# A decoder step's gate stage rebuilt: outer products on ACT, wide sums on DVE, one-column norm sums, pool branch split early

## The diff under test

- The state of the samples: eight ACT copies with a scale make the outer product of x and B of a piece; DVE adds the whole piece in one operation, multiplies it with C in another and sums in a third. Before, DVE did 8 scaled additions and 8 multiply-and-sum pairs a piece. B and C rows are spread by separate matmuls with separate waits.
- The norm sums: `ysq` is the weight operand and a single column of ones the moving one, 4 small matmuls for each pair of tiles; the sums arrive as columns, and the DVE operations that read a diagonal out go away. There are two square roots for the prompt in place of four.
- The pool branch: its high and low parts go to buffers of their own (`pool_hi`, `pool_lo`), made during the last tiles of the second gate by ACT, DVE and POOL.
- The order: the state's and edges' transposes move inside the first gate tiles, the transposes of y and the norm sums between the halves of tiles; the squares start during the first gate; POOL's order of decays, windows and pair sums is new; the first state loads are issued earlier.
- The projection of y takes its first 1024 rows first, and POOL makes 4 of the 8 low parts of the other half.

```diff
...
+TURN_MID = {2: (0,), 3: (3,), 4: (6,), 5: (9,), 6: (12,), 7: (14,)}
+TURN_END = {2: (1, 2), 3: (4, 5), 4: (7, 8), 5: (10, 11), 6: (13,), 7: (15,)}
+SQUARES = {4: (0, 1), 5: (2, 3), 6: (4, 5), 7: (6, 7), 9: (8, 9), 11: (10, 11), 12: (12, 13), 13: (14, 15)}
+POOL_HI = {12: (0, 1), 13: (2, 3, 4), 14: (5, 6, 7)}
+POOL_LO_DVE = 2
+Y_LO_POOL = (4, 5, 6, 7)
+U_X = 24 - len(Y_LO_POOL)
...
+        ysq = [xs_tok[:, :, f * P:(f + 1) * P] if f < 8 else ysq_buf[f % 4][:] for f in range(16)]
+        pool_hi = at("pool_hi", [P, KT, TT], R_2, R32)
+        pool_lo = at("pool_lo", [P, KT, TT], R_3, R32)
...
             pool.wait_ge(out_ssm, 16)
-            for n in range(1, 9):
+            for n in range(3, 9):
                 decay_state(n)
...
+                windows(n - 3, win_sum_a)
+                if n >= 6:
+                    add_pair(n - 6)
+            decay_state(9)
+            pool.wait_ge(yt_mm, 16)
+            windows(6, win_sum)
+            add_pair(3)
+            decay_state(10)
+            decay_state(11)
+            windows(7, win_sum)
+            add_pair(4)
+            decay_state(12)
+            decay_state(13)
+            add_pair(5)
+            decay_state(14)
+            pool_lo_part(2)
+            pool_lo_part(3)
+            add_pair(6)
+            decay_state(15)
+            add_pair(7)
             for k in range(4, KT):
-                pool.wait_ge(pool_hi, D_ORDER.index(k) + 1)
-                nc.gpsimd.tensor_tensor(a_lo[:, k, :], pu[:, k, :], a_hi[:, k, :].bitcast(F32), ALU.subtract).then_inc(pool_lo_p, 1)
-
+                pool_lo_part(k)
+
+            for n, k in enumerate(Y_LO_POOL):
+                pool.wait_ge(uh_ready, 16 + k + 1)
+                nc.gpsimd.tensor_tensor(b_lo[:, k, 0:SEQ], zs[:, k + 8, 0:SEQ], b_hi[:, k, 0:SEQ].bitcast(F32),
+                                        ALU.subtract).then_inc(pool_lo_p, 1)
...
+            def outer_products(n):
+
+                b, j = n // 2, n % 2
+                act.wait_ge(b_mm, b + 1)
+                if n >= 2:
+                    act.wait_ge(bc_used, n - 1)
+                for t in range(8):
+                    tt = 8 * j + t
+                    last = nc.scalar.activation(outer[n][:, t, :], aux[:, 0, tt // 4 * P:(tt // 4 + 1) * P], ACT.Copy,
+                                                scale=xdt_s[:, tt, b:b + 1])
+                last.then_inc(outer_ready, 1)
...
+            outer_products(0)
+            outer_products(1)
+            for k in range(16):
                 t = T_GA + k
                 act.wait_ge(gemm_done, t + 1)
                 split_hi(act, t + 2)
-                nc.scalar.activation(halves(gate_a[:, k, :]), in_slot(t % 2), ACT.Tanh, scale=0.5).then_inc(evacuated[t % 2], 1)
...
+                gate = gate_a[:, k, :] if k < 8 else gate_b[:, k - 8, :]
+                nc.scalar.activation(halves(gate), in_slot(t % 2), ACT.Tanh, scale=0.5).then_inc(evacuated[t % 2], 1)
                 store_state(k)
...
+                if k + 2 < 16:
+                    outer_products(k + 2)
+                for f in SQUARES.get(k, ()):
+                    y_square(f)
+                for kk in POOL_HI.get(k, ()):
+                    if kk == 0:
+                        act.wait_ge(pool_sum_s, 2)
+                        act.wait_ge(sq_used, 8)
+                        act.wait_ge(pool_sum, KT)
+                    if kk == 5:
+                        act.wait_ge(sq_used, 14)
+                    nc.scalar.activation(pool_hi[:, kk, :], pu[:, kk, :], ACT.Copy).then_inc(pool_hi_s, 1)
+                if k in (10, 14):
+                    y_root((k - 10) // 4)
+
...
+            def update_s(n):
+
+                S = sring[ring(n)]
+                dve.wait_ge(st_dec, n + 1)
+                dve.wait_ge(outer_ready, n + 1)
+                nc.vector.tensor_tensor(S[:], S[:], outer[n][:], ALU.add).then_inc(st_new, 1)
+
+            def read_s(n):
 
                 b, j = n // 2, n % 2
-                dve.wait_ge(st_dec, n + 1)
-                dve.wait_ge(bc_mm, b + 1)
-                for t in range(8):
-                    tt = 8 * j + t
-                    gg = tt // 4
-                    S = sring[n % SR][:, t, :]
-                    ins = nc.vector.scalar_tensor_tensor(out=S, in0=aux[:, 0, gg * P:(gg + 1) * P],
-                                                         scalar=xdt_s[:, tt, b:b + 1], in1=S, op0=ALU.mult, op1=ALU.add)
-                ins.then_inc(st_new, 1)
+                S, prod = sring[ring(n)], outer[n]
...
-                ins.then_inc(bc_used, 1)
+                dve.wait_ge(c_mm, b + 1)
+                chain(nc.vector.tensor_tensor(prod[:].rearrange("p (g t) n -> p g t n", g=2), S[:].rearrange("p (g t) n -> p g t n", g=2),
+                                              aux[:, 1, 2 * j * P:(2 * j + 2) * P].rearrange("p (g n) -> p g n", g=2).unsqueeze(2)
+                                              .to_broadcast([P, 2, 4, N_STATE]), ALU.mult))
+                nc.vector.tensor_reduce(y_s[:, 8 * j:8 * j + 8, b:b + 1], prod[:], AX.X, ALU.add).then_inc(bc_used, 1)
...
+            dve.wait_ge(end_tr, 1)
+            nc.vector.tensor_copy(bc_s[:, :].rearrange("p (j n) -> p j n", j=2), aux[0:2 * NS, 0:2, :]).then_inc(end_ev, 1)
+            for k in range(16):
+                if k >= 1:
...
+                for f in TURN_END.get(k - 1, ()):
+                    gate_y(f)
+                update_s(k)
+                for f in TURN_MID.get(k, ()):
+                    gate_y(f)
+                read_s(k)
+                if k == 11:
+                    y_inverse(0)
+                if k >= 12:
+                    scale_y(2 * k - 24)
+                    scale_y(2 * k - 23)
+                if k == 13:
+                    for kk in range(POOL_LO_DVE):
+                        pool_lo_part(kk)
+            split_lo(dve, T_POOL + 1)
+
+            y_inverse(1)
+            chain(nc.vector.tensor_tensor(tmp_s[:, 0:16, :], acts_s[:, 0:16, :], exp_s[:, :, 16:17].to_broadcast([P, 16, NS]), ALU.mult))
+            dve.wait_ge(bc_used, 16)
+            chain(nc.vector.tensor_tensor(y_s[:], y_s[:], tmp_s[:, 0:16, :], ALU.add))
+            nc.vector.tensor_tensor(y_s[:], y_s[:], zs[:, :, SEQ:TT], ALU.mult).then_inc(ys_ready, 1)
...
+            y_lo(0, a_hi, a_lo)
+            scale_y(8)
             pool_gated(0)
+            y_lo(1, a_hi, a_lo)
+            scale_y(9)
             pool_gated(1)
...
+            y_lo(6, a_hi, a_lo)
+            pool_gated(7)
+            y_lo(7, a_hi, a_lo)
+            split_lo(dve, T_POOL + 3)
+            for f in range(11, 16):
+                scale_y(f)
+            for k in range(8):
+                if k not in Y_LO_POOL:
+                    y_lo(8 + k, b_hi, b_lo)
+            dve.wait_ge(ys_hi, 2)
...
+                    pe.wait_ge(yt_ev, 15)
+                if k == 4:
+                    pe.wait_ge(y_rms, 1)
                 pe.wait_ge(sq_added, k + 1)
-                nc.tensor.matmul(aux[:, 2 + k // 2 % 2, :], ones[:], ysq[k][0][:], start=(k % 2 == 0), stop=(k % 2 == 1)).then_inc(sq_used, 2)
+                for c in range(NCH):
+                    last = nc.tensor.matmul(aux[:, 2, k // 2 * NCH + c:k // 2 * NCH + c + 1], ysq[2 * k][:, c, :], ones[:, 0:1],
+                                            start=(k % 2 == 0 and c == 0), stop=(k % 2 == 1 and c == NCH - 1), skip_group_check=True)
+                last.then_inc(sq_used, 2)
...
-            for k in range(8):
+            for k in range(16):
+                if k % 2 and k < 15:
+                    spread_b((k + 1) // 2)
+                gemm(pe, T_GA + k, a_hi, a_lo, kts=range(0, 4))
+                if k == 0:
+                    pe.wait_ge(y_ready, 16)
+                    turn_state(0)
+                    turn_state(1)
+                    pe.wait_ge(end_ev, 1)
+                    spread_b(0)
                 if k % 2 == 0:
-                    spread_bc(4 + k // 2)
-                gemm(pe, T_GB + k, a_hi, a_lo)
-                if k >= 2 and k % 2 == 0:
-                    y_rows(k // 2 - 1)
-                y_sums(k)
-
-            pe.wait_ge(bc_used, 16)
+                    spread_c(k // 2)
+                for f in TURN_MID.get(k, ()):
+                    turn_y(f)
+                if k >= 8:
+                    y_sums(k - 8)
+                if k in (12, 14):
+                    y_rows((k - 12) // 2)
+                gemm(pe, T_GA + k, a_hi, a_lo, kts=range(4, 8))
+                if k == 0:
+                    turn_state(2)
+                    turn_state(3)
+                if k == 1:
+                    turn_pool_edges()
+                for f in TURN_END.get(k, ()):
+                    turn_y(f)
+
+            pe.wait_ge(lo_ready, T_POOL + 1)
+            pe.wait_ge(pool_lo_s, POOL_LO_DVE)
+            pe.wait_ge(pool_lo_p, KT - POOL_LO_DVE)
+            pe.wait_ge(evacuated[1], uses(T_POOL) + 1)
...
                 if n == 2:
```

(184 more changed lines are left out.)

211 lines of the change are left out of this document (64 added, 147 removed).

## What the kernel has to compute

```python
def ssd_branch(z, xbc, dt_raw, conv_buf, ssm0, conv_w, conv_b, dt_bias, a_log, d_skip, norm_w):
    ...
    y, s_fin = ssd_scan(xs, dt, A, Bm, Cm, s0)   # S_t = exp(dt_t A) S_{t-1} + dt_t x_t B_t^T, y_t = S_t C_t
    y = y + d_skip.astype(jnp.float32).reshape(SSD_GROUPS, SSD_HPG)[:, :, None] * xs
    y = y.reshape(b, L, D_INNER) * jax.nn.silu(z.astype(jnp.float32))
    yg = y.reshape(b, L, SSD_GROUPS, D_INNER // SSD_GROUPS)
    yg = yg * lax.rsqrt(jnp.mean(yg * yg, axis=-1, keepdims=True) + EPS)
    y = yg.reshape(b, L, D_INNER) * norm_w.astype(jnp.float32)
    ...
def pool_branch(u, pool_buf, start_pos, pool_w, pool_scale):
    ...
    d = (mean - u.astype(jnp.float32)).reshape(b, L, POOL_GROUPS, POOL_GW)   # mean over 2/4/8/16 positions
    out = jnp.einsum('blgc,gcd->blgd', d, pool_w.astype(jnp.float32)).reshape(b, L, POOL_WIDTH)
    out = out * pool_scale.astype(jnp.float32)
    return out.astype(u.dtype), new_buf

def layer(x, conv_buf, ssm0, pool_buf, mem_k, mem_v, start_pos, p):
    u = rmsnorm(x, p['norm_mix'])
    proj = u @ p['w_in']
    ...
    ya, new_conv, new_ssm = ssd_branch(...)
    yb, new_pool = pool_branch(...)
    merged = jax.nn.sigmoid(ga) * (ya @ p['w_ssd_proj']) + jax.nn.sigmoid(gb) * yb
    x = x + merged @ p['w_o']
    x = x + cross_attn(rmsnorm(x, p['norm_x']), mem_k, mem_v, p['w_xq'], p['w_xo'])
    hmid = rmsnorm(x, p['norm_mlp']) @ p['w_up']
    x = x + jnp.square(jax.nn.relu(hmid)) @ p['w_down']
```

## Where the time went without the edit

| what | value |
| --- | --- |
| time, median of 3 runs | 1311.05 us (1305.78 to 1311.16) |
| profiled execution: its time, its span | 1310.71 us, 1309.0 us |
| busy, whole span | PE 1249.1 us (95%), DVE 738.3 (56%), ACT 449.7 (34%), POOL 152.2 (12%) |
| 440 to 460 us (first gate) | PE 19.07 of 20 us, DVE 15.79, ACT 4.59, POOL 19.40, granted clock 1.00 |
| 480 to 500 us (second gate) | PE 16.02 of 20 us, DVE 15.88, ACT 8.96, POOL 14.44, granted clock 0.95 |
| 550 to 560 us (pool branch) | PE 3.87 of 10 us, DVE 9.93, ACT 7.42, POOL 5.59, granted clock 0.80 |
| 600 to 620 us (later stage) | PE 20.00 of 20 us, DVE 7.46, ACT 4.71, POOL 0.00, granted clock 1.00 |

### Profiler output for the unedited kernel

The page is one execution under the profiler, slowest core; times in us unless marked ns, Lnnn a source line. Parts: engine busy times, 40 slices in busy tenths (PEclk is TensorE's granted clock), DMA queues, the critical chain, the costliest instruction groups (busy, mean ns, idle before and its releaser), DMA issues.

```text
span 1309.0 us, 23811 instructions
## 1 busy us (share of the span) xinstructions
PE 1249.1 (95%) x9795; PEld 1186.2 (91%) x9795; DVE 738.3 (56%) x1446; ACT 449.7 (34%) x743; POOL 152.2 (12%) x176
## 2 busy tenths in 40 slices
PE   6999999999999999889999999899999999999996
PEld 5999998999888887779999998669999999999995
DVE  5677866666777887873435437533533433433433
ACT  4344423333332124532224323434431331421422
POOL 1000002000102977400002000001000000000000
PEclk8999989999999998999999999999999999999998
DMA  6423222222213775522332727733223332223321
GB/s 223 120 66 96 65 65 70 65 65 65 65 33 112 224 217 163 158 98 98 97 123 72 257 97 260 263 120 98 81 98 97 97 97 81 81 96 97 98 65 66
DMA packets 139214, 147.54 MB, mean 113 GB/s; under 512 B 4210, under 2 KB 132386, under 8 KB 138817
## 3 DMA queue, kind: packets, MB, share of 16 engines
q1 hardware_dynamic: 119124, 126.98, 30.5%
q10 hardware_dynamic: 18096, 8.62, 2.3%
q0 software_dynamic: 1904, 10.65, 2.2%
HBM read 130.21 MB, written 16.68 MB: 112 GB/s over the span
## 4 chain that ended last, share of the span: by engine, by line
PE 85%; DVE 7%; ACT 2%; issue 2%; POOL 2%; DMA 1%; SPq 0%; DVEq 0%; ACTq 0%
PE slot L390 69%; PE slot L1818 2%; PE aux L1669 2%; ACT w_hi L368 1%; PE aux L1892 1%; PE aux L1662 1%; PE aux L1663 1%; DVE w_lo L375 1%; PE slot L1913 1%; DVE sring L1233 1%; POOL win_sum L575 1%; DMA vr<-in_conv_b 1%; DVE junk_s L1240 1%; DVE junk L1421 1%; PE aux L1646 1%
## 5 line engine op out<-in xcount | busy, mean ns | idle before, releaser
L375 DVE TENSOR_TENSOR w_lo<-w_raw,w_hi 128x1024 fp32r<-128x1024 f32 x186 | 233.5, 1255 | 354.0 <-ACT w_hi L368 354.0
L368 ACT ACTIVATE w_hi<-w_raw 128x1024 fp32r<-128x1024 f32 x186 | 196.9, 1059 | 570.0 <-PE slot L390 532.1
L390 PE MATMUL slot<-a_hi,w_hi 128*128 128x260 f32 x1408 | 297.5, 293 | 0.0
L390 PE MATMUL slot<-a_hi,w_lo 128*128 128x260 f32 x1408 | 285.1, 284 | 0.0
L390 PE MATMUL slot<-a_lo,w_hi 128*128 128x260 f32 x1408 | 284.6, 284 | 0.0
L390 PEld LDWEIGHTS slot<-a_hi,w_hi 128*128 128x128 f32 x1408 | 221.3, 190 | 14.8 <-issue 12.3
L390 PEld LDWEIGHTS slot<-a_lo,w_hi 128*128 128x128 f32 x1408 | 218.7, 190 | 0.0
L390 PEld LDWEIGHTS slot<-a_hi,w_lo 128*128 128x128 f32 x1408 | 218.6, 190 | 0.0
L390 PE MATMUL slot<-b_hi,w_hi 128*128 128x260 f32 x640 | 129.0, 283 | 1.6 <-DVE gate_b L1292 1.6
L390 PE MATMUL slot<-c_hi,w_hi 128*128 128x260 f32 x640 | 129.4, 283 | 0.2 <-DVE c_lo L1374 0.2
L390 PE MATMUL slot<-b_hi,w_lo 128*128 128x260 f32 x640 | 129.0, 283 | 0.0
(11 more groups left out here) (389 smaller groups left out, 1545.3 us busy)
## 6 DMA issues: line engine op xcount, KB each, us to landing
w_raw<-in_w_in SPq DMA_DIRECT2D x32, 1024.0 KB, 5.7
w_raw<-in_w_up SPq DMA_DIRECT2D x16, 1024.0 KB, 5.3
w_raw<-in_w_down SPq DMA_DIRECT2D x16, 1024.0 KB, 5.1
sring<-in_state_ssm SPq DMA_DIRECT2D x16, 512.0 KB, 4.0
out_ssm_sample<-sring ACTq DMA_DIRECT2D x16, 512.0 KB, 3.9
w_raw<-in_w_ssd_proj SPq DMA_DIRECT2D x8, 1024.0 KB, 5.1
cache<-in_cache_mem_k SPq DMA_DIRECT2D x8, 1024.0 KB, 7.2
cache<-in_cache_mem_v SPq DMA_DIRECT2D x8, 1024.0 KB, 6.6
```

Of the source, the lines that this page charges most:

```text
L368: nc.scalar.activation(w_hi[:, t % 2], w_raw[:, t // 2 % 2, :, t % 2 * P:t % 2 * P + P], ACT.Copy).then_inc(hi_ready, 1)
L375: nc.vector.tensor_tensor(w_lo[:, t % 2], w_raw[:, t // 2 % 2, :, t % 2 * P:t % 2 * P + P], w_hi[:, t % 2].bitcast(F32), ALU.subtract).the ...
L390: last = nc.tensor.matmul(slot[t % 2][:, h, 0:HALF], w[:, t % 2, k, :], act[:, k, h * HALF:(h + 1) * HALF], start=(start and k == 0 and n ...
```

## A guess before measuring

PE was taken to bound the gate stage and DVE the stretch behind it; 4 + 5 + 8 - 6 is 11 us, all reaching the end, giving 1300 us, range 1289 to 1312.

## Timing with the edit

Change in run time: +0.75%.

The kernel became slower: 1319.59 us median of 4 runs (1317.61 to 1320.27), against 1308.49 us for the kernel before in the same session (1305.78 to 1311.16, 4 runs). The ratio is 1.0075, with a 95% interval of 1.0052 to 1.0097. The forecast was 1300 us.

The account below looks back on a forecast made before the run.

Parts of the forecast that it names:

- 4 us in front of the gate: Ahead of the first gate tile: transposes and the copy move under it, saving an estimated 4 us of the 10.2.
- 5 in the norm sums: Norm sums: 8.3 us of PE and 3.6 us waiting for POOL; single columns leave about half, a gain of 5.
- 8 in the pool branch: Between gate tiles and projection of y: operands already split, so the 27.7 us shrink, a gain of 8.
- 6 us of stalls: Last three gate tiles: PE stalls about 6 us as pair 6's sum waits behind two low parts waiting for ACT.
- POOL keeps its work: Gate stage: POOL's work stays and now stands between the tiles, giving back about 6 us in PE stalls.
- the new division of the state's update between DVE and ACT: State update beside the gate stage, which PE bounds: the new division buys little by itself.
- its strongest other way: Late POOL windows and decays stall PE 15 us or more, 27.7 us stay: about 1316; slower by over 0.5%: 0.08.
- the other half of that way: Behind the gate tiles: DVE, slowed beside POOL, keeps the 27.7 us before the projection of y.

## Afterwards

### Why the prediction was wrong

The forecast was 1300 us, from three gains (4 us in front of the gate, 5 in the norm sums, 8 in the pool branch) less 6 us of stalls; the kernel took 1319.6, 11.1 us more than before.

**The main cause: the state's wide addition on DVE slows POOL, and POOL sets the pace of the second gate.** The kernel before added the outer product from PSUM; the changed one adds two SBUF tensors, 1024 elements wide. Wherever such an operation of DVE meets one of POOL, one waits for the other: 21 POOL operations are stretched by about 1.0 us each in place of 13, and POOL's windows (the trailing means of the pool branch) take 58.4 us in place of 47.4. With only the addition put back to PSUM, and ACT's outer products still made, the kernel took 1308.4 us, 11.2 less than the changed one, and the windows 47.2 us; without the outer products it took 1306.1. Neither of the two other costs found is as large. With the two other costs below taken away first, the addition still costs 9.7 us (1305.8 against 1296.1). The three together cost 23.5 us, against 12.8 us that the rest of the change gains: hence a loss of about 11.

That it is the two SBUF inputs and not the width is read from the trace: DVE's product and sum of the same 1024 elements, one with an input in PSUM and one with a single input, stretch nothing, though the runs changed width and source together. The Trainium skill's page "SBUF — State Buffer", section "Who interferes with whom", states that a DVE instruction with two SBUF inputs contends with a GpSimd instruction that reads SBUF, and one with at most one SBUF input outside certain fast modes does not. The trace agrees: the addition and the weight split, both with two SBUF inputs, stand beside all 21 stretched operations; the product that reads PSUM and the one-input sum stand beside stretched ones only together with those.

**The step that failed: "POOL keeps its work".** The prediction gave back 6 us for one pair sum (POOL's addition of two squared tiles, which the norm sums read) queued behind two low parts (POOL's part of the split of the pool branch's operands), took every POOL operation at its length of before, and put the new division of the state's update between DVE and ACT at nearly nothing; that division holds the addition that cost 11.2 us. It had named the right mechanism as its strongest other way, with POOL so late that PE stalls by 15 us or more and a time of 1316 us, but as the unlikely case; the other half of that way, a pool branch as long as before, did not come. PE's waits in the second gate rose from 3.6 to 14.1 us, that gate took 84.5 us in place of 65.1, and the granted clock in it fell from 0.95 to 0.86. With all three costs undone the clock is 1.00 there.

**The stall that was foreseen.** The pair sum behind the low parts was right: the wait in the gate's tile 14 is 5.8 us, 6 were forecast. With the last pair sums put first, the kernel took 1311.6 us, 8.0 less: the wait's 5.8 us and more behind it.

**In front of the gate: the gain was counted, its price was not.** The first gate tile did start 5 us earlier (4 were forecast). But the transposes of the prompt's state now end under the first tiles, so the store of that state is issued at 429.3 us in place of 418.8, and POOL, whose windows reuse the store's buffer, starts them at 441.9 in place of 432.3. With the transposes put back ahead of the first tile the kernel took 1313.8 us, 5.8 less: the term of plus 4 was minus 6.

**The norm sums: the gain hung on POOL, not on single columns.** 5 us were forecast for single columns. The 64 small matmuls are 10.1 us busy, the 16 wide ones were 9.3, and the wait for POOL grew from 3.6 to 8.7 us. With all three costs undone they are 8.0 us busy, at granted clock 1.00, and nothing waits: 4.9 us less than the 9.3 and 3.6 of before, of which 3.6 are the wait for POOL and at most 1.3 the matmuls. That this comes to the 5 forecast is luck: the single columns were to halve the matmuls' time as well as the wait.

**The pool branch: right.** From the last gate tile to the projection of y it takes 21 us in place of 28; 8 were forecast, 7 came. With all three costs undone this shows, with a second gate of 62.0 us in place of 65.1 in which PE waits for nothing: 1296.1 us, 12.8 under the kernel before.

What stays open: whether ACT's load costs anything, as the 2.3 us put down to it come from two runs whose spread is about as large, and why the three gains together are 3.8 us short of their sum was not tried. That the addition gives back 13.5 us alone and 9.7 behind the other two says that it and they share a part.

### What to carry to other kernels

Before work moves onto wide SBUF-to-SBUF operations of DVE, look at what GpSimd does in the same stretch, and price its operations as stretched; here an addition 9.6 us cheaper on DVE (24.9 us busy in place of 34.5) cost 11.2 us of the kernel through GpSimd. An engine that was 60 to 86% busy in a stage, as POOL was in the second and the first gate, and gets there later, with one more engine waiting on its results, is the next bottleneck: write down its whole queue, with the start of its first operation, before counting gains on the engine that bounds the stage now. Moving work off the critical engine can delay a store whose buffer another engine needs.

### What the runs showed of the hardware

- A DVE operation with two SBUF inputs and a GpSimd operation that meet run one behind the other, and both sides pay: the addition takes 1554 ns on average where the shortest took 1.21 us, and GpSimd's window addition goes from 1034 to 1526 ns on average.
- Eight small scaled additions that read PSUM (342 ns each in the records, overlapping, 2.15 us for eight in the timeline) were better for the kernel than one wide addition of 1.21 us between two SBUF tensors: 1308.4 against 1319.6 us, with ACT's outer products made in both.
- In fp32, a matmul of one column, each with its own 128 columns of weights, is not cheap: 246 ns each in the records at granted clock 1.00 (64 in 8.0 us), against 590 ns for 512 columns at that clock (16 in 9.3 us, some of them at the lower clock), and four are needed for one.
